# Expert weights in 16 KB runs, with the w1 and w3 products reading their moving operand at a step of four elements

**Trace summary.** One profiled execution on the slowest core, in us unless ns is written; L12 is line 12 of the kernel. 1 busy time (PEld: TensorE's weight loads), 2 busy tenths in 40 slices (PEclk: granted clock), 3 DMA queues, 4 the chain that ended last, 5 costly groups with the idle time before them and its releaser, 6 DMA issues.

```text
span 2474.5 us, 27350 instructions
## 1 busy us (share of the span) xinstructions
PE 2101.4 (85%) x10638; PEld 1047.5 (42%) x10639; DVE 460.0 (19%) x1089; ACT 441.8 (18%) x804; POOL 90.0 (4%) x154
## 2 busy tenths in 40 slices
PE   5899999999994979989677599999998767777774
PEld 3444445544442434434233254445687333323332
DVE  3113224421013000000000421323413100000003
ACT  2043232320002101101000114323302000000001
POOL 0110000000001000000000100000000100000000
PEclk8999999999996989999888799999999788888887
DMA  9985210032315688898999755101264899999993
GB/s 340 301 296 173 102 43 26 34 136 85 119 68 208 236 339 312 301 374 328 402 402 401 239 176 216 69 34 59 94 248 159 335 397 405 402 400 399 401 394 131
DMA packets 203094, 592.97 MB, mean 240 GB/s; under 512 B 26492, under 2 KB 26932, under 8 KB 203028
## 3 DMA queue, kind: packets, MB, share of 16 engines
q1 hardware_dynamic: 163252, 495.40, 52.8%
q10 hardware_dynamic: 26880, 51.91, 5.9%
q0 software_dynamic: 12896, 44.73, 5.4%
HBM read 557.29 MB, written 38.43 MB: 241 GB/s over the span
## 4 chain that ended last, share of the span: by engine, by line
PE 68%; DMA 25%; DVE 3%; ACT 1%; issue 1%; POOL 1%; SPq 0%; DVEq 0%; ACTq 0%; POOLq 0%
DMA units<-in_w 21%; PE ps L486 19%; PE ps L489 14%; PE ps L793 13%; PE ps L767 5%; PE ps L776 4%; PE ps L468 3%; PE ps L498 2%; PE ps L528 2%; PE ps L586 2%; PE ps L545 2%; DMA units<-in_w_in 1%; DMA units<-in_w_ada 1%; PE ps L603 1%; PE ps L557 1%
## 5 line engine op out<-in xcount | busy, mean ns | idle before, releaser
L486 PE MATMUL ps<-units 128*128 128x512 f32 (+1 forms) x1408 | 476.4, 500 | 13.7 <-ACT units L913 8.2
L793 PE MATMUL ps<-units 128*64 128x512 f32 x1216 | 312.4, 673 | 195.0 <-DMA units<-in_w 195.0
L489 PE MATMUL ps<-units 128*128 128x512 f32 x800 | 376.2, 610 | 7.3 <-DMA units<-in_w_in 7.3
L486 PEld LDWEIGHTS ps<-units 128*128 128x128 f32 x1408 | 269.1, 192 | 218.8 <-issue 192.9
L767 PE MATMUL ps<-units 128*64 128x512 f32 x1216 | 272.3, 601 | 2.0 <-DVE units L1343 2.0
L776 PE MATMUL ps<-units 128*64 128x256 f32 x2432 | 268.9, 379 | 0.0
L793 PEld LDWEIGHTS ps<-units 128*64 128x64 f32 x1216 | 94.7, 155 | 387.1 <-issue 383.4
L489 PEld LDWEIGHTS ps<-units 128*128 128x128 f32 x800 | 144.9, 192 | 179.9 <-issue 168.5
L776 PEld LDWEIGHTS ps<-units 128*64 128x64 f32 x2432 | 174.2, 137 | 104.5 <-issue 21.7
L468 PE MATMUL ps<-constants,units 128*128 128x128 f32 x812 | 129.0, 303 | 94.8 <-DMA units<-dispatched 37.0
L1028 ACT ACT_TABLE_LOAD x38 | 48.8, 1283 | 797.7 <-PE ps L767 797.7
(11 more groups left out here) (169 smaller groups left out, 1183.0 us busy)
## 6 DMA issues: line engine op xcount, KB each, us to landing
units<-in_w SPq DMA_DIRECT2D x96, 4096.0 KB, 25.4
units<-in_w_in SPq DMA_DIRECT2D x26, 2048.0 KB, 7.8
units<-in_w_ada ACTq DMA_DIRECT2D x20, 2048.0 KB, 10.5
units<-dispatched POOLq DMA_DIRECT2D x84, 128.0 KB, 5.6
expert_out<-units ACTq DMA_DIRECT2D x76, 128.0 KB, 5.9
dispatched<-units POOLq DMA_DIRECT2D x17, 512.0 KB, 6.9
units<-in_w_ada SPq DMA_DIRECT2D x4, 2048.0 KB, 18.2
expert_out<-units POOLq DMA_DIRECT2D x16, 512.0 KB, 4.3
```

The source lines that it names most:

```text
L486: mm = nc.tensor.matmul(ps[:, i, 0:N], w[:, k, i * P:(i + 1) * P], src[:, k, 0:N], start=(k == 0), stop=(k == kk - 1), skip_group_check=True)
L489: mm = nc.tensor.matmul(ps[:, BANK[cix, i], :], hT[:, k, i * P:(i + 1) * P], w[:, k, :], start=(k == 0), stop=(k == kk - 1), skip_group_ch ...
L793: mm = nc.tensor.matmul(ps[64 * a:64 * a + 64, 4, :], hbT[:, k % 4, k // 4, :], W2[:, k, a * 512:(a + 1) * 512], start=(k == 0), stop=(k = ...
```

**Old kernel.**

| what | value |
|---|---|
| median of 3 runs | 2472.02 us (2471.07 to 2472.32) |
| span of the profiled execution | 2474.5 us |
| TensorE matmul busy | 2101.4 us (85%) |
| VectorE, ScalarE, GpSimd busy | 460.0, 441.8, 90.0 us |
| HBM read, written | 557.29 MB, 38.43 MB |
| expert weight loads (`units<-in_w`) | 96 of 4096 KB |

**Reference program.**

```python
def moe_ffn(h, w_router, b_router, w1, w3, w2):
    ...
    def run_block(args):
        tok, e = args
        xb = h_pad[tok]
        return (jax.nn.silu(xb @ w1[e]) * (xb @ w3[e])) @ w2[e]

    y = lax.map(run_block, (buf_tok.reshape(n_blocks, MOE_BLOCK), blk_expert)).reshape(P, D)
    y = y * buf_w[:, None].astype(y.dtype)
    return jnp.zeros((N + 1, D), y.dtype).at[buf_tok].add(y)[:N]
```

**Patch.** Three things change together. The loads of w1, w3 and w2 put rows `a*512 + 4*p + c` of the matrix on partition `p`, where they put rows `k*128 + p`; each partition then reads two runs of 16 KB (four neighbouring rows of 4 KB), where it read eight runs of 4 KB. The contraction index of the tokens is permuted to match, by the copy that makes `h2n`. The hidden index has to meet the new order of w2, so the products with w1 and w3 take their 512 moving columns with a step of four elements and write PSUM without one.

```diff
             def load_expert(l, e, which, buf, name):
 
                 w = {"w1": w1, "w3": w3, "w2": w2}[which][l]
-                src = w[bass.ds(e, 1)].rearrange("a (k p) n -> p (a k) n", p=P)
-                sp.dma_start(buf, src).then_inc(moe[l][name], 16)
+                src = w[bass.ds(e, 1)].rearrange("x (a p c) n -> p (x a) (c n)", a=2, p=P)
+                sp.dma_start(buf.rearrange("p (a c) n -> p a (c n)", a=2), src).then_inc(moe[l][name], 16)
...
+                def quarters(w, k, a):
+
+                    return w[:, k, a * 512:(a + 1) * 512].rearrange("p (q c) -> p c q", c=4)
...
-                            mm = nc.tensor.matmul(ps[64 * a:64 * a + 64, 1, :], xbT[:, k % 4, k // 4, :],
-                                                  W1[par][:, k, a * 512:(a + 1) * 512], start=(k == 0), stop=(k == KT - 1),
+                            mm = nc.tensor.matmul(ps[64 * a:64 * a + 64, 1, :].rearrange("s (c q) -> s c q", c=4), xbT[:, k % 4, k // 4, :],
+                                                  quarters(W1[par], k, a), start=(k == 0), stop=(k == KT - 1),
                                                   skip_group_check=True)
...
-                                c0 = a * 512 + part * 256
-                                mm = nc.tensor.matmul(ps[64 * a:64 * a + 64, (2, 5)[part], 0:256], xbT[:, k % 4, k // 4, :],
-                                                      W3[par][:, k, c0:c0 + 256], start=(k == 0), stop=(k == KT - 1),
+                                mm = nc.tensor.matmul(ps[64 * a:64 * a + 64, (2, 5)[part], 0:256].rearrange("s (c q) -> s c q", c=2),
+                                                      xbT[:, k % 4, k // 4, :],
+                                                      quarters(W3[par], k, a)[:, 2 * part:2 * part + 2, :], start=(k == 0), stop=(k == KT - 1),
                                                       skip_group_check=True)
...
-                    nc.scalar.activation(h2n[:, i, :], ps[:, b:b + 2, :].rearrange("p b n -> p (b n)"), ACT.Copy).then_inc(r_natc, 1)
+                    nc.scalar.activation(h2n[:, i, :].rearrange("p (a c q) -> p a q c", a=2, c=4),
+                                         ps[:, b:b + 2, :].rearrange("p a (q c) -> p a q c", c=4), ACT.Copy).then_inc(r_natc, 1)
```

**Outcome.** Slower: a run takes 13.2% more time than it did.

The changed kernel takes 2798.73 us (2798.0 to 2801.1) where the kernel before takes 2471.86 us in the same runs: a ratio of 1.1323, with a 95% interval of 1.1307 to 1.1339. It is 13% slower, 326.9 us.

The account below looks back on a forecast made before the run. Transfers were taken to set the pace in ten of forty slices (619 us). From about 2472 us, some 31 us less for faster loads and 2 us more for copies was forecast as 2440 us, range 2414 to 2476 us.

Parts of the forecast that it names:

- the price of the stepped moving operand: In the w1 and w3 products, reading every fourth column should stream as before, at 601 ns per 512-column record: no cost.
- The rival that came true: Stepped reads halve TensorE's rate in w1 and w3: 541 us doubles, waits hide 195 us, about 2820 us; chance of slower 0.19.
- The long runs: In the expert weight loads, 16 KB runs raise the rate about 5%, to 422 GB/s, saving about 31 us over ten slices.
- a packet pays a small fixed cost: In the weight loads, an assumed small cost per packet, with a quarter of the descriptors for the same bytes.
- The ceiling of the fabric: For the weight loads, 435 GB/s at most, limiting the gain to 8% of 619 us, about 48 us.
- The permuted copy: In the routing copies, six writes with a step, of about 1 us each, add 2 us in all.
- The small transfers: The x blocks' own loads may queue behind longer packets, but are asked for a block ahead; no size given.

**Why the prediction was wrong.**

The prediction was 2440 us, in a range of 2414 to 2476 us, with a chance of 0.19 for slower. The time was 2798.73 us.

**The step that failed** is the price of the stepped moving operand (the weights of w1 and w3, which TensorE takes in column by column, here every fourth one). The prediction took it as nothing: a record of 512 columns takes 601 ns, 1.17 ns a column, and that was read as a slow intake with room for scattered reads. The main cause of the outcome is that this read runs at about half the rate. With the w1 and w3 products reading at a step of four and everything else as before, the kernel took 2798.48 us, the whole of the loss. The w1 product of a block took 14.57 us instead of 7.04 us. The reasoning was at fault too: 1.17 ns a column is the length of a whole record, part of which doesn't depend on its columns and overlaps the next record. The two lengths of record in the kernel before, 601 ns for 512 columns and 379 ns for 256, differ by 0.87 ns a column; in the changed kernel, at 1078 and 630 ns, they differ by 1.75. And 32 such records fitted into 7.04 us, 0.43 ns a column, because the two halves of the product ran side by side. No row of the kernel before held a stepped moving operand, so there was nothing to read "free" from.

**What the cost depends on.** Per block, against a contiguous read, a step of two elements cost 1.05 times, three 1.56, four 2.07 and eight 2.10. Counting the 16-byte groups touched for every four float32 elements read gives one for no step, two for a step of two, three for a step of three and four for a step of four or more. The pace fits if an element takes one unit of time, and a group never less than two: 4, 4, 6, 8 and 8 units for steps of one, two, three, four and eight, which is 1, 1, 1.5, 2 and 2 times. The four measured prices lie within about 5% of that. This count was fitted after the runs, which are all in float32 and of which those with steps of two, three and eight were timed once. The Trainium skill, page Advanced Engine Details and Errata, section SBUF Cachelines, states of SBUF's 16-byte cachelines that at least two hits on one are needed to absorb the access latency. The runs agree with it: a step of two, with two hits on each, costs 1.05 times, and a step of four, with one, 2.07 times. With both halves of the product sent to the same 64 partitions of PSUM, where they can't run side by side, the step still cost 2.07 times (28.96 against 13.99 us), so each stream is slowed by itself. The same step of four as a pattern of one dimension cost the same 14.62 us, so it isn't the number of dimensions; that run wrote PSUM as the kernel before does, so it isn't the writes.

**The rival that came true.** The prediction named halved reads as the way to end slower and gave them 2820 us: 541 us doubled, less 195 us of waits. The sizes measured were +281.4 us for w1 and +286.9 us for w3, -195.0 us of waits, and -43.1 us of w2 records that no longer ran at a low granted clock, a term that it lacked; together +330.2 us against 326.9 us. The mechanism and its price were there, and the weight given to it was too low. That the 2820 us lay only 21 us above the measured time is in part luck: the two products cost 27 us more than a doubling of their records (568.3 against 541.2 us), and the w2 records gave 43 us back. That last term is the granted clock: in the kernel before, a w2 product that followed 9.17 us of standing still had a granted clock of 0.50 (the 1.2 GHz level) in its first 4 us and took 9.35 us, while in the changed kernel TensorE doesn't stand still in that stage, its granted clock is 1.00 there, and the w2 product takes 7.09 us.

**The long runs.** The direction was right and the size too large. The prediction forecast a rate 5% higher, 422 GB/s, and 31 us of gain; with 2 us for the copies its own terms come to 2443 us and not to 2440. That a packet pays a small fixed cost was its assumption, and no run tried it apart. With the long runs alone the full slices went from 402 to 414 GB/s, 3%, and the kernel took 2447.43 us against 2473.04 us, a ratio of 0.9894 (0.9877 to 0.9910), 25.6 us. The wait of the w2 product for weights fell from 195.0 to 170.7 us. The ceiling of the fabric that the Trainium skill puts at 435 GB/s, page DMA: Bandwidth & Descriptors, section Where 436 GB/s comes from, isn't contradicted: no slice of 61 us went above 415 GB/s, and no run here shows the ceiling itself. In the changed kernel this gain is worth nothing, because the transfers no longer set the pace: TensorE is busy for 150 of 150 us in the second layer's experts, with a DMA share of 0.85. From one w2 product to the next it takes 36.9 us, while an expert's transfers at 4 KB runs need 32.6 us, and the kernel with the step but without the long runs takes the same time (2798.48 us).

**The permuted copy.** The prediction allowed 2 us for six stepped copies, too little. The copy of the kernel before and of the one with the long runs alone (minimum, median and maximum in ns):

```profile
L1019 ACT ACTIVATE units<-ps x6: 1023/1024/1033, 774.0 to 1913.4; 128x1024 f32<-128x1024 f32 x6
```

```profile
L1022 ACT ACTIVATE units<-ps x6: 1944/1961/1987, 770.4 to 1901.1; 128x1024 f32<-128x1024 f32 x6
```

Each takes 0.94 us longer, 5.6 us in all; how much of it lay on the path was not measured apart. It is inside the 25.6 us of gain.

**The small transfers** did take longer to land with the long runs alone: the block loads from `dispatched` took a median of 7.1 us, 5.6 us before. That they stood behind longer packets is not shown: beside the step the long runs brought them in sooner, 2.8 us against 4.5 us. With the long runs alone TensorE waited for them 36.0 us, against 37.0 us before, so this cost nothing, as forecast.

**What to carry to other kernels.**

A layout that makes the loads longer can move the scatter into the reads of TensorE's moving operand, and there it is paid once per block instead of once per expert. With float32 keep the moving step at one or two elements; here three cost half again, four and eight double. Before a gain on the transfers is bought with TensorE's time, work out how long an expert's products take at the slower pace and whether that is still less than its loads (here 36.9 against 32.6 us), and get the pace of a product from its block (the records that fit in a stretch), not from the length of one record.

**What the runs showed of the hardware that was not expected.**

- The price of a moving step in float32 saturates: 1.05, 1.56, 2.07 and 2.10 times at steps of two, three, four and eight. It fits a charge of at least two element times for each 16-byte group touched, whatever the distance between groups.
- Two halves of a product that go to different 64 partitions of PSUM run side by side even while each is slowed by its step: 14.57 us together, 28.96 us one after the other.
- Going from 4 KB to 16 KB runs raised a saturated load rate by only 3%, 402 to 414 GB/s.
- A copy from PSUM on ScalarE of 128x1024 float32 took 1024 ns before and 1961 ns when permuted. It reads PSUM in order and writes neighbouring elements 128 elements apart, so there too a scattered access in SBUF came with nearly twice the time, 1.92 times; its cause was not tried apart.
